# The opening of a hybrid backbone layer laid out by halves of the modulation

## The edit

The four groups of the modulation are taken in the order 0, 2, 1, 3, so that the first two give shift and scale of the chunks 0 to 3 of the inner dimension, and the last two those of 4 to 7. The products of the first four jobs begin with chunks 0 to 3 on the first half, and six of the 32 filter tiles, the last two groups of the modulation and their flips follow; then the four jobs end with chunks 4 to 7. The pieces of `w_mod` go to five places instead of four, two of them in `u`, and the first two pieces are loaded ahead of `x`; loads of the filter's last layer and of the decay go from ScalarE's queue to SyncE's. The sum of squares of group 0 is made by matmuls on each chunk in the place of additions on GpSimd. Three times two matmuls on zeros (`keep_busy`), whose result nobody reads, stand at the beginning. Cut to its core:

```diff
@@ -145,8 +145,10 @@
     FEATS = 2 * POS_BANDS + 1
     MOD1 = 2 * KD
     MOD_GROUPS, PER = MOD1 * P // BANK, BANK // P
-    WM = 4
+    MOD_SLOT = (0, 1, 2, 3, 4, 1, 2, 3)
     CHUNKS = 2 * KH
+    MOD_ORDER = (0, 2, 1, 3)
+    FIRST_JOBS, EARLY_TILES = 4, 6
     GROUPS = SEQ // BANK
...
         x_group, diag = core.x_group, sb("diag", [P, BANK])
+        cond_pad, = under(("cond_pad", [P, KD, PAD]))
         conv_v, carry = sb("conv_v", [P, 2, BANK + 1]), sb("carry", [P, 2, CHUNKS, 2])
...
         w12, = under(("w12", [P, 2, P]))
         ksel, ksum = sb("ksel", [P, 2, D_HYENA]), sb("ksum", [P, 2, D_HYENA])
...
@@ -215,9 +222,22 @@
 
         def tiles_at(j):
 
-            if not 0 <= j < TILE_JOBS:
+            if not FIRST_JOBS <= j < TILE_JOBS:
                 return range(0)
-            return range(j * N_TILES // TILE_JOBS, (j + 1) * N_TILES // TILE_JOBS)
+            first, last = (EARLY_TILES + (n - FIRST_JOBS) * (N_TILES - EARLY_TILES) // (TILE_JOBS - FIRST_JOBS) for n in (j, j + 1))
+            return range(first, last)
+
+        def mod_piece(n):
+
+            return (mod_0[:, :, :], mod_1[:, :, :], mod_2[:, :, :], u[:, :, 0:BANK], u[:, :, BANK:2 * BANK])[MOD_SLOT[n]]
+
+        def mod_come(n):
+
+            return wm_in[MOD_SLOT[n]], 16 * MOD_SLOT[:n + 1].count(MOD_SLOT[n])
+
+        def halves_of(t):
+
+            return t.rearrange("p (s k) -> p s k", s=2)
 
 
...
@@ -261,9 +281,9 @@
         def _(sp):
             def load_mod(n):
 
-                if n >= WM:
-                    sp.wait_ge(wm_used, n - WM + 1)
-                sp.dma_start(wm[:, n % WM, :, :], d["w_mod"][:, n % 2, :, ds(BANK * (n // 2), BANK)]).then_inc(wm_in[n % WM], 16)
+                if MOD_SLOT[n] in MOD_SLOT[:n]:
+                    sp.wait_ge(wm_used, MOD_SLOT.index(MOD_SLOT[n]) + 1)
+                sp.dma_start(mod_piece(n), d["w_mod"][:, n % 2, :, ds(BANK * MOD_ORDER[n // 2], BANK)]).then_inc(mod_come(n)[0], 16)
 
             for c in range(2):
                 sp.dma_start(z[:, ds(quarter * c, quarter)], d["z"][:, ds(quarter * c, quarter)]).then_inc(z_in[c], 16)
@@ -273,16 +293,31 @@
                         sp.dma_start(w1[FEATS * h:FEATS * h + FEATS, ds(64 * h, 64)], d["filt_w1"]).then_inc(w1_in, 16)
             for h in range(2):
                 sp.dma_start(w2[64 * h:64 * h + 64, ds(64 * h, 64)], d["filt_w2"]).then_inc(w2_in, 16)
+            for n in range(2):
+                load_mod(n)
             for h in range(2):
                 half_k = slice(KD // 2 * h, KD // 2 * h + KD // 2)
                 sp.dma_start(x_group[:, half_k, :], d["x"][half_k, :, ds(0, BANK)].rearrange("k p t -> p k t")).then_inc(x0_in[h], 16)
-            for n in range(6):
+            for n in range(2, 4):
                 load_mod(n)
-            for c in range(OUTER):
+            for c in range(2):
                 ring.load(sp, c, d["w_in"][U0 + c])
+            for s in range(2):
+                sp.dma_start(decay[:, s, :], d["decay"][s:s + 1, :].partition_broadcast(P)).then_inc(const_in, 16)
+            sp.dma_start(neg_t[:, :, :], d["neg_t"]).then_inc(const_in, 16)
+            sp.dma_start(drop[:, :, :], d["drop"]).then_inc(const_in, 16)
+            for c in range(2, FIRST_JOBS):
+                ring.load(sp, c, d["w_in"][U0 + c])
+            for n in range(4, 6):
+                load_mod(n)
+            sp.wait_ge(kept_busy, 3)
+            for s in range(2):
+                sp.dma_start(w3[rows[s], s, :], d["filt_w3"][:, ds(D_HYENA * s, D_HYENA)]).then_inc(const_in, 16)
+                at = FILTER_HIDDEN * (1 - s)
+                sp.dma_start(w3[at:at + 1, s, :], d["filt_b3"][s:s + 1, :]).then_inc(const_in, 16)
             for n in range(6, 2 * MOD_GROUPS):
                 load_mod(n)
-            for c in range(OUTER, CHUNKS):
+            for c in range(FIRST_JOBS, CHUNKS):
                 ring.load(sp, c, d["w_in"][U0 + c])
             for g in range(1, GROUPS + 1):
                 for k in range(KD):
@@ -309,12 +344,11 @@
 
             def add_squares(g):
                 for k in range(1, KD):
-                    pool.wait_ge(x_sq, (KD - 1) * g + k)
+                    pool.wait_ge(x_sq, KD + (KD - 1) * (g - 1) + k)
                     pool.wait_ge(x_used, KD * g + k)
                     out = xsum[:, 0:width(g)]
                     nc.gpsimd.tensor_tensor(out, out, sq[:, k % 2, 0:width(g)], ALU.add).then_inc(x_used, 1)
 
-            add_squares(0)
             for c in range(CHUNKS):
                 ring.split_lo(pool, c)
...
@@ -332,13 +366,15 @@
 
             def modulation(g):
 
-                if g >= 2:
-                    pe.wait_ge(mod_out, g - 1)
+                if g == 2:
+                    pe.wait_ge(mod_out, 1)
+                elif g == 3:
+                    pe.wait_ge(kc_done, EARLY_TILES - 1)
                 for h in range(2):
                     n = 2 * g + h
-                    pe.wait_ge(wm_in[n % WM], 16 * (n // WM) + 16)
+                    pe.wait_ge(*mod_come(n))
                     for k in range(KD // 2):
-                        last = nc.tensor.matmul(part_ps[PAD * k:PAD * k + PAD, g % 2, :], cond_pad[:, KD // 2 * h + k, :], wm[:, n % WM, k, :],
+                        last = nc.tensor.matmul(part_ps[PAD * k:PAD * k + PAD, g % 2, :], cond_pad[:, KD // 2 * h + k, :], mod_piece(n)[:, k, :],
                                                 start=(h == 0), stop=(h == 1))
                     last.then_inc(wm_used, 1)
                 pe.wait_ge(wm_used, 2 * g + 2)
@@ -348,8 +384,8 @@
 
                 pe.wait_ge(mod_out, g + 1)
                 for n in range(PER):
-                    c = PER * g + n
-                    last = nc.tensor.matmul(ms[:, ds(MOD_COL + 2 * c, 2)], mod_row[:, ds(P * c, P)], core.corec[:, FOLD:FOLD + 2], start=True, stop=True)
+                    c = PER * MOD_ORDER[g] + n
+                    last = nc.tensor.matmul(ms[:, ds(MOD_COL + 2 * c, 2)], mod_rows[g][:, ds(P * n, P)], core.corec[:, FOLD:FOLD + 2], start=True, stop=True)
                 last.then_inc(mod_flip, 1)
 
...
@@ -373,35 +409,73 @@
                     pe.wait_ge(layer, 3 + 2 * (t // (N_T // 2)) + s)
                 if n >= 2:
                     pe.wait_ge(kc_done, n - 1)
-                nc.tensor.matmul(part_ps[:, n % 2, :], sines(s, t), w3[:, s, :], start=True, stop=True).then_inc(tile_mm, 1)
+                if n in (0, 1):
+                    pe.wait_ge(mod_out, 2 + n)
+                if n == EARLY_TILES:
+                    pe.wait_ge(mod_out, MOD_GROUPS)
+                nc.tensor.matmul(part_ps[:, (n + 1) % 2, :], sines(s, t), w3[:, s, :], start=True, stop=True).then_inc(tile_mm, 1)
 
             def step(j, k):
                 g, c = jobs[j]
                 return product(nc, acc[:, j % BANKS, :], ring.hi[:, c, k, :], ring.lo[:, c, k, :], act_hi[:, slot(g, k), :], act_lo[:, slot(g, k), :],
                                k == 0, k == KD - 1)
 
+            def keep_busy():
+                for _n in range(2):
+                    last = nc.tensor.matmul(rs_all, w3[:, 0, 0:P], w3[:, 1, :], start=True, stop=True)
+                last.then_inc(kept_busy, 1)
+
+            pe.wait_ge(w3_zeroed, 1)
+            keep_busy()
             pe.wait_ge(w1_in, 32)
             for c in range(2):
                 pe.wait_ge(z_in[c], 16)
                 filter_layer(0, c)
+                if c == 0:
+                    keep_busy()
             pe.wait_ge(set_in, 48)
             pe.wait_ge(silu, 1)
             modulation(0)
+            keep_busy()
             pe.wait_ge(w2_in, 32)
-            for c in range(2):
+            for c, chunks in enumerate((range(5), range(5, KD))):
                 pe.wait_ge(layer, c + 1)
                 filter_layer(1, c)
-            mean_square(0)
-            for g in range(1, MOD_GROUPS):
-                modulation(g)
+                for k in chunks:
+                    pe.wait_ge(x_sq, k + 1)
+                    for m in range(PER):
+                        last = nc.tensor.matmul(ms[:, ds(SQ_COL + PER * k + m, 1)], sq_and_sum[:, k % 3, ds(P * m, P)], core.mean[:, 0:1], start=True, stop=True)
+                    last.then_inc(x_used, 1)
+            pe.wait_ge(x_used, KD)
+            pe.sem_inc(ms_done, 1)
+            modulation(1)
             pe.wait_ge(eps_added, 1)
-            for g in range(MOD_GROUPS - 1):
+            for g in range(2):
                 flip_rows(g)
             spread_rms(0)
-            flip_rows(MOD_GROUPS - 1)
+            pe.wait_ge(argument, 4)
+            for k in range(KD // 2):
+                pe.wait_ge(act_lo_done, k + 1)
+                for j in range(FIRST_JOBS):
+                    if k == 0:
+                        pe.wait_ge(ring.ready, j + 1)
+                    step(j, k)
+            modulation(2)
+            for n in range(EARLY_TILES):
+                tile(n)
+            modulation(3)
+            pe.wait_ge(mod_done, 1)
```

(254 more changed lines are left out.)

## The computation

```python
D_MODEL, SEQ, D_ATTN, D_HYENA, CTX_LEN = 1024, 2048, 512, 512, 256

def rmsnorm(x, g):
    return x * lax.rsqrt(jnp.mean(x * x, axis=-1, keepdims=True) + RMS_EPS) * g

def hyena_filter(L, w1, b1, w2, b2, w3, b3, sin_freq, decay):
    ...
    h = jnp.sin(sin_freq[0] * (z @ w1 + b1))        # z: 2048 x 33
    h = jnp.sin(sin_freq[1] * (h @ w2 + b2))
    h = (h @ w3 + b3).reshape(L, 2, D_HYENA)
    h = (h * jnp.exp(-t[:, None, None] * jnp.abs(decay)[None])).astype(jnp.float32)
    k_circ = jnp.concatenate([h[:, 0], jnp.zeros((1, D_HYENA), jnp.float32), h[:0:-1, 1]], axis=0)
    return k_circ / jnp.sum(jnp.abs(k_circ), axis=0, keepdims=True)

def reference(x, c, ctx, ...):
    sh_mix, sc_mix, g_mix, sh_ffn, sc_ffn, g_ffn = jnp.split(silu(c) @ w_mod + b_mod, 6)
    ctx_mod = the same of c_ctx, its first two parts
    h = rmsnorm(x, norm_mix_pre) * (1 + sc_mix) + sh_mix
    q, k, v, hy, gl = split_proj(h @ w_in + b_in)
    y_na = neighbourhood_attention(axial_rope(q), axial_rope(k), v, q, k_c, v_c, na_rpb)
    y_hy = hyena_branch(hy, hy_conv_w, hy_conv_b, hyena_filter(...), hy_skip)   # x0 * long_conv(x1 * v)
    x = x + g_mix * rmsnorm(merge_branches(y_na, y_hy, gl, ...), norm_mix_post)
    h = rmsnorm(x, norm_ffn_pre) * (1 + sc_ffn) + sh_ffn
    return x + g_ffn * rmsnorm(conv_ffn(h, ...), norm_ffn_post)
```

## The kernel as it stood

| | |
|---|---|
| measured, median of 3 (us) | 998.13 (993.89 to 1002.54) |
| profiled execution: time, span of its slowest core (us) | 991.74, 990.0 |
| spans of all cores (us) | 977.9 to 990.0 |
| PE busy over the span | 869.3 us, 88% |
| DVE, ACT, POOL busy | 71%, 42%, 41% |
| mean granted TensorE clock, all cores | 0.941 to 0.952 |
| DMA, 0 to 60 us: mean share of the queues' engines by 10 us | 0.65, 0.97, 0.99, 0.99, 0.92, 0.91 |

### One profiled run, no edit

One profiled execution on the slowest core, in us unless ns is written; L12 is line 12 of the kernel. 1 busy time (PEld: TensorE's weight loads), 2 busy tenths in 40 slices (PEclk: granted clock), 3 DMA queues, 4 the chain that ended last, 5 costly groups with the idle time before them and its releaser, 6 DMA issues. The chain is left out here.

```text
span 990.0 us, 12989 instructions; the slowest of 8 cores (977.9 to 990.0 us)
## 1 busy us (share of the span) xinstructions
PE 869.3 (88%) x4884; PEld 718.0 (73%) x4884; DVE 700.0 (71%) x1040; ACT 419.6 (42%) x694; POOL 401.6 (41%) x203
## 2 busy tenths in 40 slices
PE   3578999999997899898897985998878799999995
PEld 0145777777783666566897984687768799999994
DVE  3848598888967799996977887577260679988003
ACT  3555466656533222220523104355224375766432
POOL 1444303030010278782234102232135187987982
PEclk9959999999999899999898987699989799999998
DMA  8942030210124232225457872122525065566651
GB/s 224 293 172 85 21 96 23 69 59 28 58 86 172 86 107 88 82 94 177 169 138 221 244 253 79 49 73 91 195 86 166 20 208 178 173 189 179 185 171 43
DMA packets 53318, 126.96 MB, mean 128 GB/s; under 512 B 6073, under 2 KB 11713, under 8 KB 53256
## 3 DMA queue, kind: packets, MB, share of 16 engines
q1 hardware_dynamic: 46930, 113.95, 36.2%
q10 hardware_dynamic: 6326, 12.18, 4.1%
HBM read 118.30 MB, written 5.77 MB: 125 GB/s over the span
## 5 line engine op out<-in xcount | busy, mean ns | idle before, releaser
L1256 POOL TENSOR_TENSOR ring_w_lo<-ring_w_raw,ring_w_hi 128x1024 fp32r<-128x1024 f32 x74 | 180.2, 2451 | 85.1 <-ACT ring_w_hi L1251 84.4
L315 POOL TENSOR_TENSOR front_xsum<-front_xsum,front_sq 128x512 f32<-128x512 f32 (+1 forms) x35 | 47.0, 1342 | 179.9 <-ACT front_sq L499 176.0
L131 PE MATMUL front_bank<-front_act_hi,front_w_hi 128*128 128x512 f32 x256 | 111.6, 436 | 9.1 <-DVE front_act_lo L683 9.1
L131 PE MATMUL up_acc<-ffn_hi,ring_w_hi 128*128 128x258 f32 x352 | 101.1, 287 | 8.2 <-DVE ffn_lo L2284 5.7
L1251 ACT ACTIVATE ring_w_hi<-ring_w_raw 128x1024 fp32r<-128x1024 f32 x74 | 77.8, 1055 | 60.0 <-DMA ring_w_raw<-in_w_down 31.8
L132 PE MATMUL front_bank<-front_act_lo,front_w_hi 128*128 128x512 f32 x256 | 102.3, 399 | 0.0
L133 PE MATMUL front_bank<-front_act_hi,front_w_lo 128*128 128x512 f32 x256 | 102.2, 399 | 0.0
L132 PE MATMUL up_acc<-ffn_lo,ring_w_hi 128*128 128x258 f32 x352 | 100.6, 286 | 0.0
L133 PE MATMUL up_acc<-ffn_hi,ring_w_lo 128*128 128x258 f32 x352 | 100.4, 285 | 0.0
L1016 PE MATMUL hy_own<-hy_x_own,hy_w_own 128*128 128x260 f32 x320 | 76.0, 394 | 5.8 <-DMA hy_w_own<-in_w_in 5.8
L1016 PEld LDWEIGHTS hy_own<-hy_x_own,hy_w_own 128*128 128x128 f32 x320 | 62.5, 196 | 23.2 <-DMA hy_w_own<-in_w_in 7.4
(11 more groups left out here) (377 smaller groups left out, 2349.6 us busy)
## 6 DMA issues: line engine op xcount, KB each, us to landing
ring_w_raw<-in_w_up SPq DMA_DIRECT2D x44, 512.0 KB, 3.6
loc_wm_and_sum<-in_w_mod SPq DMA_DIRECT2D x64, 256.0 KB, 3.9
ring_w_raw<-in_w_down SPq DMA_DIRECT2D x22, 512.0 KB, 3.5
hy_w_own<-in_w_in SPq DMA_DIRECT2D x20, 512.0 KB, 4.1
front_wm<-in_w_mod SPq DMA_DIRECT2D x8, 1024.0 KB, 16.2
x_group<-in_x SPq DMA_DIRECT2D x24, 256.0 KB, 3.0
att_bias<-in_rpb SPq DMA_DIRECT2D x16, 288.0 KB, 2.8
front_w_raw<-in_w_in SPq DMA_DIRECT2D x8, 512.0 KB, 12.9
```

Source lines behind the costliest of these rows:

```text
L131: nc.tensor.matmul(out, w_hi, x_hi, start=first, stop=False)
L315: nc.gpsimd.tensor_tensor(out, out, sq[:, k % 2, 0:width(g)], ALU.add).then_inc(x_used, 1)
L1256: self.nc.gpsimd.tensor_tensor(self.lo[:, slot, :, :], self.raw[:, slot, :, :] if there is None else there, self.hi[:, slot, :, :].bitcast ...
```

## A guess before measuring

TensorE, 97% busy from 89.6 us on, was taken to bound the kernel, so time saved ahead comes out of the total. 3 us at job 3's end plus 5.6 us for six tiles, some 8 to 9 us, gave 990 us, range 979 to 1001.

## Measured

Change in run time: +0.45%.

The changed kernel took 1002.97 us (median of 20 runs) against 997.8 us for the kernel before; the ratio is 1.0045, with a 95% interval of 1.0025 to 1.0065.

What follows compares the result with a forecast made beforehand.

Steps and rivals of the forecast that it cites:

- the serial chain: Between the halves: last quarter's reduction and sine, six tiles, last modulation, flips, columns; second half's first product at 81 us.
- Where the time goes once the products run: From 89.6 us on TensorE is 97% busy, so a microsecond saved ahead of it comes out of the total.
- First product near 46 us: Opening: first product starts once row sums, root, sixteen flips and the first scaled chunk are done, near 46 us.
- Early products done at 59 us: Four jobs' first halves, 48 matmuls on chunks 0 to 3, end near 59 us.
- the late weight chunks: Third and fourth weight chunk, later in the queue, also hold the first halves, which end near 59 us.
- Second halves from 81 us and job 3's end at 99 us: Second half's first product at 81 us, its last low part at 89, job 3's end at 99 us.
- The second start: Products on the second half: first at 81 us, last low part at 89, end of job 3 at 99 us.
- Credit of 5.6 us for six tiles: At job 3's end six filter tiles are already done, at 0.94 us each, 5.6 us more gain.
- The idle matmuls cost at most a microsecond: The matmuls of no use lie in idle time and cost at most a microsecond.
- The way to the other side: Sparse stretch around tiles loses the clock, 36 products go slow, chain ends 10 us later: 1004 us; no chance given.
- 3 us from job 3's end: Job 3's end comes at 99 us after the change against 102 us before, 3 us of gain.

## Looking back

### Why the prediction was wrong

The step that failed: the prediction let the 48 early products (the first halves of the first four jobs) be done at 59 us, and started the serial chain behind them from there. They were done at 71.3 us.

The main cause of the slowdown: the changed kernel needs a second chain of work before it can finish its first jobs, and that chain stands behind the early products instead of beside them. In the trace TensorE runs its instructions in the order of the program: the third modulation group taken (group 2) begins at 71.2 us, straight behind the last early product, and the six filter tiles behind it. On VectorE and ScalarE the last reduction and sine of the filter stand behind the chunks that feed these products, until 69.1 us. Only then come the tiles, the last modulation group, the flips, the columns and a second, slow start of the products at 89.5 us. The proof is in two moves. With the early products taken behind the last flips the next phase began 5.3 us sooner than in the changed kernel, as the mean of the cores, so the early start, seen as 17 us in the trace, is worth less than nothing there; the times of that run (1.0014 of the time of before, 0.9977 to 1.0051) are too wide to show it by themselves. With the last reduction also moved into VectorE's idle time ahead of the chunks, the next phase began 12.0 us sooner, and the kernel took 0.9929 of the time of before (0.9903 to 0.9954), against 1.0045 for the changed kernel. The reduction moved alone gave nothing in that phase (306.7 against 306.4 us), since the early products still held TensorE.

Point by point:

- **Where the time goes once the products run: right.** The prediction said that TensorE bounds the phase behind the opening and that what is saved or lost before it comes out of the total. Between the changed kernel and its six variants the end of the phase lies up to 19.8 us apart (294.4 to 314.2 us), and the mean of the cores' times in the executions compared does too (980.1 to 999.9 us). Against the kernel before, the phase ended 4.8 us later and the kernel took 0.45% longer, 4.5 us.
- **First product near 46 us: missed by 6 us** (51.6 us as the mean). In the trace the row sums' last 24 matmuls (35.1 to 40.3 us) and modulation group 1 (to 44.1 us) stand one after another on TensorE, at a granted clock of 0.50 and 0.52, and ahead of them a filter layer that waited for the third pair of idle matmuls. That pair takes 3.75 us; without it the first product came 1.6 us earlier and the kernel was no faster (1.0051 against 1.0045 of the time of before). No run shows what the other 4 us hang on.
- **Early products done at 59 us: missed by 12 us** (71.3 us on the slowest core); **this is the step that decided.** Six of the 12 us are the late first product, and six are that the products took 19 us and not 13. The prediction had named the late weight chunks, but counted them as arrival from memory. What held the products was the order of ScalarE, which split chunks 1 to 3 of the weights between the activation's high parts, and GpSimd behind it, at 2.6 us each, until 60.2 us. With these chunks split ahead the products ended at 65.7 us on the same core, and the kernel was level with before (1.0006, 0.9980 to 1.0033). Up to 64.2 us the granted clock was 0.50, so that a matmul took 0.43 us and not 0.23.
- **Second halves from 81 us and job 3's end at 99 us: missed by 8 and 11 us, as a consequence.** The chain between the halves had been given 22 us, with 1.5 us a tile (in the trace six tiles take from 73.6 to 82.3 us). It took 18.2 us, from 71.3 to 89.5 us, since the last reduction and sine, counted as its first part, ran beside the early products and were done at 69.1 us. But it was started at 59 us, and it starts when the early products are through TensorE. The second start was also sized as 8 us from the first product to the last low part, which held (89.5 to 98.2 us), and then 10 us to job 3's end, where it took 12 on that core (110.3 us).
- **Credit of 5.6 us for six tiles: half of it was wrong.** The kernel before has three tiles behind it at the end of job 3, so only three more are gained, 2.8 us; the phase behind job 3 took 196.4 us in place of 199.2. These are the tiles of the kernel before on core 1, where job 3's result is copied at 102.4 us (a tile is two of the counted matmuls; the last line belongs to a tile that has only begun):

```profile
88.60 1.88 PE L376 MATMUL front_bank<-front_w,u 128*128 128x512 f32 x4
...
95.81 1.02 PE L376 MATMUL front_bank<-front_w,u 128*128 128x512 f32 x2
...
102.16 1.02 PE L376 MATMUL front_bank<-front_w,u 128*128 128x512 f32 x2
```

  For 0.94 us a tile the sum was right only as long as the jobs have room for them. With all 32 tiles put behind 24 jobs, jobs 4 to 27, the six cost 17.3 us, so that the tiles' place between the halves was the better one, even though it lies on the chain.
- **The idle matmuls cost at most a microsecond: near.** Without the third pair, which stands in the chain and not in idle time, the phase ends 1.1 us sooner, and no difference shows in the time. The first two pairs were not taken out; they lie where TensorE waits for data.
- **The way to the other side: the time was near, the mechanism only in part.** The prediction named as a rival that the sparse stretch loses the clock, that the 36 products of jobs 1 to 3 go at the slow pace and that the serial chain ends 10 us later, with 1004 us. Measured were 1003 us. The chain did end 9 us later (98.2 against 89 us), but because it started 12 us late, not because it was longer. The clock was lost (0.50 from 89.5 to 101.8 us), but it was back after some six of the 36 products. That the time came so close is partly luck.

In numbers, the prediction had 3 us from job 3's end and 5.6 us from tiles, a gain of 8.6 us. Measured were a loss of 7.6 us at job 3's end and a gain of 2.8 us behind it, what three tiles take: a loss of 4.8 us in the phase.

One part of the early stretch comes from two engines meeting. VectorE's low part of the activation takes 0.75 us alone and 2.35 to 2.5 us while GpSimd makes low weights, and the scaling, which reads one of its inputs from PSUM, takes 0.73 us in both cases. The kernel before has this too, with low parts of 2.2 us; new is that the reduction and the sine stand behind them. The Trainium skill, page "SBUF — State Buffer", section "Who interferes with whom", says that a VectorE instruction with two inputs in SBUF contends with a GpSimd instruction that reads SBUF, and that one with at most one such input does not, outside VectorE's two-port modes. The trace agrees with both halves: 2.35 us is also the length of one GpSimd split, and the scaling stays at 0.73 us.

### What to carry to other kernels

An early start of part of the work is worth only what it takes off the chain that ends last; ask what the engine's in-order queue puts behind the early work, and price that chain from the early work's end. Two chains that wait side by side hide each other: moved one at a time they gave -0.3 and 5.3 us, and moved together 12.0 us. Count at the same milestone what each version has already done, tiles here, before giving credit for it.

### What the runs showed that was not expected

- Behind the first phase the changed kernel lost another 5.4 us in its profiled execution against that of the kernel before, in code that is the same in both. The cause stays open.
- With the weight chunks 1 to 3 split ahead of the activation's high parts, so with the order of ScalarE alone changed and no work added or removed, the phase was 4.3 us shorter. The products no longer wait for GpSimd, and an idle GpSimd also lets VectorE's low parts go at 0.8 us in place of 2.4.
- Six tiles are 5.6 us of TensorE's time, but cost 17.3 us when the 24 jobs behind have to take 32 of them and not 26: 7.8 us more of idle TensorE (on one core 6.6 us of waits for VectorE from 110 us on), and about 3.5 us of clock, which was granted at 0.93 and 0.97 in two windows where it was 1.00.
- The matmuls of the filter layer that follow two idle matmuls went from 0.85 to 0.43 us each at about 6.5 us on the time axis, where those of the kernel before were at 0.85 us until 36 us. No run leaves out these first idle matmuls, so what they are worth at the end is not shown.
